# Two-layer gMLP / RG-LRU trunk on eight cores: the last outputs of block 2 dealt out over the tail, the scan states copied by GpSimd, the first weights asked for at once

### What is the reference?

```python
def rms_norm(x, w):  return x * rsqrt(mean(x*x, -1) + 1e-6) * w

# layer A: gMLP over chunks of 128 positions, width 2048, 8 groups
z = rms_norm(x, w0) @ w_in;  u, v, g = split(z, 3)
v = layer_norm(gelu(v)) ;    s = tril(w_s) @ v  + b_s      # per chunk and group
x = x + (gelu(u) * s * silu(g)) @ w_out

# layer B: RG-LRU, width 1536, 12 heads of 128
xb, g = split(rms_norm(x, w1) @ w_in, 2)
xc = causal_conv4(xb)
r, i = sigmoid(xc @ gate_a + ba), sigmoid(xc @ gate_x + bx)  # per head
a = exp(-8 * r * softplus(-lam));  b = sqrt(1 - a*a) * i * xc
h[t] = a[t] * h[t-1] + b[t]                                  # over the sequence
x = x + (h * silu(g)) @ w_out
return rms_norm(x, norm_f_w)
```

### Which lines change?

Five things are edited.

1. Start. POOL no longer waits for x's first block before it asks for the first two weight chunks. SP issues x's fourth block only when the second has landed. ACT begins with a one-column square of a constant (it waits for the constant alone), and its first scaling stands ahead of the second block's square; DVE's takes-out of block 0 stands ahead of block 3's mean.
2. The 36 state copies go from DVE, behind each scan, to POOL, ahead of the product that uses the scan.
3. `OB_LAST`: block 2's eight output units stand at tail offsets 0, 1, 2, 3, 4, 6, 7, 10 (before 0, 0, 1, 1, 2, 2, 2, 3).
4. `PART_LAST` and `FINAL_LAST`: the first parts of the last outputs, the squares, the mean and the scalings of block 2's final norm are placed to match.
5. `B_LAST`: the last block's first two squares of layer B's norm stand one slot later, the scalings of its blocks 0 and 1 in one slot. The `LAG` table only names numbers that stay as they were.

```diff
-OB_LAST = (1, 1, 2, 2, 3, 3, 3, 4)
+OB_LAST = (1, 2, 3, 4, 5, 7, 8, 11)
...
-PART_AT = by_slot((TAIL + (10, 11, 12, 12, 12, 13, 14, 14)[i], i) for i in range(8))
+PART_LAST = (12, 12, 13, 13, 14, 14, 14, 15)
+FINAL_LAST = ((7, 10, 10, 11), (13,), (13, 16, 17, 18))   # before (10, 11, 11, 11), 12, (13, 15, 15, 17)
...
+B_LAST = ((-3, -2, 0, 0), (-2, -2, 1, 1), (0, 0, 1, 1), (-3, 0))
+# before (-4, -3, 0, 0), (-2, -1, 0, 1), (0, 0, 1, 1), -3 and 0
...
         load("A", 0, 0)
         e.dma_start(out=par[:, :], in_=par_d).then_inc(d_par, 16)
-        for j in range(1, 4):
-            load("A", 0, j)
+        load("A", 0, 1)
+        load("A", 0, 2)
+        w.wait_ge(d_x[1], 16)
+        load("A", 0, 3)
...
         def y_product(m):
             w.wait_ge(s_h, m + 1)
+            if m < ALONE:
+                e.tensor_copy(out=hstate[:, m % NCB:m % NCB + 1],
+                              in_=thi_buf(m)[:, 511:512]).then_inc(s_hs, 1)
             w.wait_ge(s_tgb, m + 1)
...
-        w.wait_ge(d_x[FIRST_X], 16)
         for i in range(2):
             load_vw(i)
...
+        w.wait_ge(s_half, 1)
+        e.activation(out=junk[:, 0:1], in_=neg_half[:, 0:1], func=AF.Square).then_inc(s_first, 1)
+        junk_by[:] = [s_first, 1]
         norm_sq("A", 0, 0)
+        norm_scale("A", 0, 0)
         norm_sq("A", 0, 1)
-        norm_scale("A", 0, 0)
...
-        for j in range(4):
-            norm_ms("A", 0, j, 1)
-        for j in range(4):
+        norm_ms("A", 0, 0, 1)
+        norm_ms("A", 0, 1, 1)
+        norm_ms("A", 0, 2, 1)
+        norm_evac("A", 0, 0)
+        norm_ms("A", 0, 3, 1)
+        for j in range(1, 4):
             norm_evac("A", 0, j)
...
                                      op1=ALU.add).then_inc(s_h, 1)
-                if m < ALONE:
-                    w.wait_ge(s_h, m + 1)
-                    e.tensor_copy(out=hstate[:, m % NCB:m % NCB + 1],
-                                  in_=thi_buf(m)[:, 511:512]).then_inc(s_hs, 1)
```

More of the change, by code:

```diff
@@ L81, in tile_slots @@
                     else x_slot(m | 1) + pair, m) for m in range(NB))
+LAG = (0, 1, 1, 3, 1, 4, 5, 2, 3, 3, 4, 6)
 X_AT = tile_slots(0, 0)
[L85 to L88, removed]
+XCB_AT = tile_slots(LAG[0], single=1)
+RI_AT = tile_slots(LAG[1], single=LAG[7])
+EXP_AT = tile_slots(LAG[2], pair=LAG[8])
+GB_AT = tile_slots(LAG[3], pair=LAG[9])
 ROOTS = 3
-SQ_AT = by_slot((x_slot(m + ROOTS - 1 - m % ROOTS) + 1 if m >= ALONE else x_slot(m | 1) + 3, m) for m in range(NB))
-SCAN_AT = tile_slots(4, pair=4)
-Y_AT = tile_slots(5, pair=6)
+SQ_AT = by_slot((x_slot(m + ROOTS - 1 - m % ROOTS) + LAG[4] if m >= ALONE else x_slot(m | 1) + LAG[8], m) for m in range(NB))
+SCAN_AT = tile_slots(LAG[5], pair=LAG[10])
+Y_AT = tile_slots(LAG[6], pair=LAG[11])
 G_END = x_slot(NB - 1) + 8
 OB_K = (9, 9, 11, 13, 14, 15, 15, 16)
-OB_LAST = (1, 1, 2, 2, 3, 3, 3, 4)
+OB_LAST = (1, 2, 3, 4, 5, 7, 8, 11)
 def ob_slot(tb, i):
@@ L108 @@
 PARTS = (HALF, 9, 10, 11, 12)
-PART_AT = by_slot((TAIL + (10, 11, 12, 12, 12, 13, 14, 14)[i], i) for i in range(8))
-FSQ_AT = by_slot((ob_slot(tb, 7) + 2 + j // 2 if tb < 2 else TAIL + (10, 11, 11, 11)[j], (tb, j))
+PART_LAST = (12, 12, 13, 13, 14, 14, 14, 15)
+PART_AT = by_slot((TAIL + PART_LAST[i], i) for i in range(8))
+FINAL_LAST = ((7, 10, 10, 11), (13,), (13, 16, 17, 18))
+FSQ_AT = by_slot((ob_slot(tb, 7) + 2 + j // 2 if tb < 2 else TAIL + FINAL_LAST[0][j], (tb, j))
                  for tb in range(3) for j in range(4))
-FMS_AT = {ob_slot(tb, 7) + 4 if tb < 2 else TAIL + 12: tb for tb in range(3)}
-FSC_AT = by_slot((ob_slot(tb, 7) + 4 + j if tb < 2 else TAIL + (13, 15, 15, 17)[j], (tb, j))
+FMS_AT = {ob_slot(tb, 7) + 4 if tb < 2 else TAIL + FINAL_LAST[1][0]: tb for tb in range(3)}
+FSC_AT = by_slot((ob_slot(tb, 7) + 4 + j if tb < 2 else TAIL + FINAL_LAST[2][j], (tb, j))
                  for tb in range(3) for j in range(4))
@@ L126 @@
 B_NORM = ((-3, 0, 1, 1), (3, 3, 6, 6), (5, 6, 6, 6))
-NSQ_AT = norm_slots(A_NORM[0], B_NORM[0], (-4, -3, 0, 0))
-NSC_AT = norm_slots(A_NORM[1], B_NORM[1], (-2, -1, 0, 1))
-NT_AT = norm_slots(A_NORM[2], B_NORM[2], (0, 0, 1, 1))
+B_LAST = ((-3, -2, 0, 0), (-2, -2, 1, 1), (0, 0, 1, 1), (-3, 0))
+NSQ_AT = norm_slots(A_NORM[0], B_NORM[0], B_LAST[0])
+NSC_AT = norm_slots(A_NORM[1], B_NORM[1], B_LAST[1])
+NT_AT = norm_slots(A_NORM[2], B_NORM[2], B_LAST[2])
 NMS_AT = dict([(SLOTS * (tb + 1) + 1, ("B", tb, 0, 4)) for tb in range(3)]
               + [(SLOTS * (tb - 1) + 29, ("A", tb, 0, 4)) for tb in range(1, 4)]
-              + [(SLOTS * 4 - 3, ("B", 3, 0, 2)), (SLOTS * 4 + 0, ("B", 3, 2, 2))])
+              + [(SLOTS * 4 + B_LAST[3][0], ("B", 3, 0, 2)), (SLOTS * 4 + B_LAST[3][1], ("B", 3, 2, 2))])
 class Waits:
@@ L182 @@
 GATES_AT = 32
-FIRST_X = 0
 X_AFTER = (7, 8, 11, 11)
@@ L394, in build_program @@
     s_const = sem("s_const")
+    s_half = sem("s_half")
+    s_first = sem("s_first")
     s_mask = sem("s_mask")
@@ L730, in y_product @@
                             in1=tg_buf(m)[:, :], op=ALU.mult).then_inc(s_y, 1)
-        e.memset(neg_half[:, :], -0.5)
+        e.memset(neg_half[:, :], -0.5).then_inc(s_half, 1)
         e.memset(ident[:, :], 0.0).then_inc(s_const, 1)
```

### What does the profiler show before the change?

One profiled execution on the slowest core, in us unless ns is written; L12 is line 12 of the kernel. 1 busy time (PEld: TensorE's weight loads), 2 busy tenths in 40 slices (PEclk: granted clock), 3 DMA queues, 4 the chain that ended last, 5 costly groups with the idle time before them and its releaser, 6 DMA issues.

```text
span 861.1 us, 14918 instructions; the slowest of 8 cores (851.4 to 861.1 us)
## 1 busy us (share of the span) xinstructions
PE 779.5 (91%) x4708; PEld 456.3 (53%) x4708; DVE 577.4 (67%) x891; ACT 479.2 (56%) x743; POOL 361.0 (42%) x321
## 2 busy tenths in 40 slices
PE   2999999898998999899998999999998999996882
PEld 1444468443444576556443477466544468762452
DVE  1376552467677874657798875456799776569977
ACT  4333421563878753464865774536667665268852
POOL 4005441103666543014574645103555755125672
PEclk8999999999999999999999999999999999999997
DMA  9999999998779799788979689897979883700004
GB/s 169 187 157 154 198 154 188 168 160 122 105 141 181 108 176 173 152 144 117 131 144 219 100 148 194 142 190 110 153 106 218 122 186 43 107 1 0 1 25 172
DMA packets 100013, 117.70 MB, mean 137 GB/s; under 512 B 2400, under 2 KB 94432, under 8 KB 99936
## 3 DMA queue, kind: packets, MB, share of 16 engines
q0 software_dynamic: 78816, 79.43, 67.0%
q1 hardware_dynamic: 21120, 37.30, 14.0%
HBM read 181.48 MB, written 14.68 MB: 228 GB/s over the span
## 4 chain that ended last, share of the span: by engine, by line
PE 45%; DVE 20%; DMA 11%; issue 11%; ACT 8%; POOL 3%; DVEq 1%; ACTq 0%; SPq 0%; POOLq 0%
PE ps L910 11%; PE ps L957 7%; PE ps L877 7%; PE ps L888 6%; PE ps L927 5%; PE ps L935 4%; DVE THI L1499 4%; DVE XC L1441 4%; DMA x<-xa 4%; DMA vw<-a_pk 3%; DMA stg<-a_pk 3%; DVE GU L1399 3%; PE ps L862 2%; DVE TH L1395 2%; DMA xa<-x 2%
## 5 line engine op out<-in xcount | busy, mean ns | idle before, releaser
L888 PE MATMUL ps<-hTA,stg 128*128 128x512 bf16 x1024 | 234.5, 383 | 9.7 <-DVE TH L1395 7.2
L888 PEld LDWEIGHTS ps<-hTA,stg 128*128 128x128 bf16 x1024 | 99.1, 99 | 127.1 <-issue 17.5
L783 POOL TENSOR_TENSOR vn<-TH,GU 128x512 bf16<-128x512 f32 x64 | 86.1, 1346 | 130.3 <-DVE TH L1406 130.3
L1441 DVE SCALAR_TENSOR_TENSOR XC<-ps,par_sb,XC 128x511 f32<-128x511 f32 x144 | 107.8, 749 | 15.5 <-DVE XC L1433 0.5
L910 PE MATMUL ps<-stg,vn 128*128 128x256 bf16 x1024 | 115.6, 272 | 2.1 <-POOL vn L783 2.1
L910 PEld LDWEIGHTS ps<-stg,vn 128*128 128x128 bf16 x1024 | 99.8, 98 | 16.1 <-issue 2.5
L927 PE MATMUL ps<-hTB,winB 128*128 128x512 bf16 x384 | 90.7, 379 | 7.9 <-DVE XC L1441 6.0
L935 PE MATMUL ps<-hTB,winB 128*128 128x512 bf16 x384 | 90.7, 388 | 2.0 <-DVE TG L1468 1.7
L693 POOL DMA_DIRECT2D stg<-a_pk x56 | 52.1, 933 | 75.9 <-PE ps L877 37.4
L798 POOL TENSOR_TENSOR AQ<-AT 128x512 f32<-128x512 f32 x42 | 48.7, 1176 | 75.9 <-ACT AT L1109 75.9
L1362 DVE BATCH_NORM_STATS2 stats<-vn 128x6 f32<-128x512 bf16 x64 | 42.6, 687 | 49.1 <-ACT vn L1134 49.0
(11 more groups left out here) (126 smaller groups left out, 1184.0 us busy)
## 6 DMA issues: line engine op xcount, KB each, us to landing
stg<-a_pk POOLq DMA_DIRECT2D x56, 1024.0 KB, 13.9
xa<-x SPq DMA_DIRECT2D x32, 512.0 KB, 9.3
stg<-b_out POOLq DMA_DIRECT2D x12, 768.0 KB, 12.4
x<-xa SPq DMA_DIRECT2D x12, 512.0 KB, 10.6
winB<-b_in POOLq DMA_DIRECT2D x4, 1536.0 KB, 38.4
out<-xa SPq DMA_DIRECT2D x12, 512.0 KB, 7.3
vw<-a_pk POOLq DMA_DIRECT2D x4, 1024.0 KB, 21.7
xs<-x SPq DMA_DIRECT2D x4, 512.0 KB, 8.7
```

Source lines behind the costliest of these rows:

```text
L783: e.tensor_tensor(out=vn[:, :, cc * 128:(cc + 1) * 128], in0=TH[cc % 2][:, :].rearrange("p (j t) -> p j t", j=4), in1=GU[cc % 2][:, :].rea ...
L888: ins = e.matmul(b[:, :], lhsT=wt[:, h, dk, n0:n0 + 128], rhs=hTA[:, dk, :], start=(dk == 0), stop=(dk == 7))
L1441: ins = e.scalar_tensor_tensor(out=xc_buf(m)[:, sh:512], in0=x_bank(m)[:, 0:512 - sh], scalar=par[:, P_CW + t * 12 + c:P_CW + t * 12 + c + 1],
```

### How fast was the old version?

| what | us |
|---|---|
| median of 3 runs (865.08 to 867.73) | 865.5 |
| the profiled execution, its own time | 862.67 |
| its span on the slowest core (core 5) | 861.1 |
| spans of the eight cores | 851.4 to 861.1 |
| PE busy in the span | 779.5 (91%) |
| DVE busy | 577.4 (67%) |
| ACT busy | 479.2 (56%) |
| POOL busy | 361.0 (42%) |

### What was expected?

No engine bounds the kernel everywhere (TensorE busy 779.5 of 861.1 us, VectorE 577.4). Start -1.0, copies -3.0 and tail -9.7 sum to -13.7, giving a median of 852 us; own range 847.5 to 856, eight in ten 846 to 860.

### What happened to the run time?

The edit saved 1.3% of the run time.

| | median, us | ratio to the kernel before on the same chip, 95% |
|---|---|---|
| before | 866.62 | |
| changed kernel | 855.19 | 0.9867 [0.9834, 0.99] |
| changed kernel again, another chip | 851.41 | 0.9874 [0.9846, 0.9903] |

What follows compares the result with a forecast made beforehand.

Steps and rivals of the forecast that it cites:

- Start: Kernel start: earlier requests bring the third weight chunk about 1 us sooner; -1.0 us, between 0 and -4.2.
- 0.84 us that earlier requests can fill: Kernel start: DMA slack in 6 to 8 us and the next two, 0.36 x 2 + 0.06 x 2.
- The three signs named: Kernel start: first chunk requests near 2 us, first v matmul near 18.5, third chunk near 37 without several us of waiting.
- Copies: State copies moved from VectorE to GpSimd: -3.0 us, between 0 and -7.9, at no cost on GpSimd.
- a copy takes at least 0.22 us out of VectorE: VectorE behind each scan: 36 copies are 7.9 us, the 22 on the chain 4.8, somewhat over half counted.
- two copies of 0.2 [...] go into that. So 0: GpSimd at each pair of products: two copies fit into the 1.62 us idle behind the pair, costing 0.
- the chain would go back to TensorE between pairs: Mixed stages: one reason to count only somewhat over half of the copies' 4.8 us on the chain, giving -3.0.
- Tail: Tail: dealt-out output units and moved norm work end the last scan 9.7 us sooner, between -3 and -13.
- the first unit's removal: Head of the tail: one output unit fewer ahead of the transposes frees TensorE 2.62 us sooner; half, 1.3, counted.
- The rival that ScalarE would bound the tail (857): Tail: ScalarE's waits stay, three squares add 3.7 instead of 0.4; gain 8.4, time 857 us; chance 0.20.
- neither the tail nor the copies pay: Tail and copies: output units lengthen each slot, copies were in slack; only the start is left, 864.5 us; chance 0.07.
- the copies cost a full product: Layer A's loop: each GpSimd copy costs 1.25 us, 16 us over 18 pairs; slower, 868 us; chance 0.05.

Runs made afterwards that it cites:

- the late copies: Kernel before with the 36 state copies still on VectorE but both behind both scans of a pair: 857.84 us, 0.9943 of before.
- the doubled ones: Kernel before with the state copies on GpSimd, each preceded by a second copy into a spare cell: 862.56 us, 0.9999 of before.
- the first two experiments: Kernel before with only the tail's part of the change: 854.48 us, 0.992; kernel before with only the state copies moved to GpSimd: 859.21, 0.9969.

### Why was the forecast nearly right, and where it was not?

- **Start: -1.0 forecast, 0 measured.** The failing step is "0.84 us that earlier requests can fill". What an earlier request buys is seen in the window of 2 to 18 us, with DMA share and GB/s at the end; before:

```profile
2.00:18.00 16.00, 3.50 (x16) 2.92 (x16) 3.10 (x8) 10.24 (x15) 7.62 (x10) 0.97 1.02 201
```

  and after:

```profile
2.00:18.00 16.00, 3.88 (x16) 3.14 (x16) 1.75 (x5) 7.45 (x13) 3.64 (x5) 1.00 1.05 205
```

  Times 16 us, the rates are 3.22 and 3.28 MB, nearly the same; the slack at 6 to 8 us was still there after (share 0.63, 0.64 before). The first v matmul stands at 19.4 in the eight-core mean of both, and over all fourteen profiled executions at 18.9 with the new start (six) and 18.8 with the old (eight). The nearest reading is that the chunks took the place of x blocks in the same stream, as the fourth block came 4.3 us later. The three signs named did come on this core (requests at 2.03, first v matmul at 18.72, no wait for the third chunk), but on one core each, and the whole time didn't follow. The start's edits were only run together: whether early requests without the held fourth block, and so without second requests 4.3 us later, would pay is not shown.
- **Copies: -3.0 forecast, -2.7 by ratio, -2.0 in the middle.** The sum came out near by luck, as its two terms were both too small and nearly cancel. VectorE's: "a copy takes at least 0.22 us out of VectorE" was read from the scan's end, but without a copy the next instruction starts before that end, and the rows give 0.30; the 22 on the chain are 6.7, not 4.8. Of these 4.4 was worth it (5.3 by the ratios), two thirds to four fifths, where the forecast had 3.0. GpSimd's: "two copies of 0.2 [...] go into that. So 0" was wrong; this part is +2.4. Five of 18 pairs had no idle, and the 1.62 behind four others is no room: it begins when GpSimd ends, since VectorE's gating product ends 0.55 after GpSimd's product. The durations were right: 0.178 in the median for the 0.2 taken. But 11 of the 36 took 0.63 to 1.02: each of these began while a VectorE operation on SBUF operands ran and ended within 0.05 of its end. The Trainium skill's GPSIMD Engine Reference, section Performance versus the Vector engine, would by its ratio have made a copy an estimated 0.30. The row decides, and 0.178 is much nearer VectorE's 0.154. The advice of the same section of the Trainium skill to keep elementwise work on VectorE fits all the same: behind both scans the copies cost VectorE no more than they cost GpSimd.
- **What caps the copies' gain** is perhaps TensorE. In the kernels with the copies as before, TensorE has 45 to 48% of the chain that ended last; with single copies on GpSimd 52 to 61%. But it is 49 to 52% with the late copies, which bring no less, and 51% with the doubled ones, which bring nothing. So this is argued, not shown. The forecast had said the chain would go back to TensorE between pairs, without a price.
- **Tail: -9.7 forecast, -8.3 measured** (108.8 to 100.5; -8.0 with the tables alone), the mechanism as laid out. Step by step, on the profiled cores:

| step | before | forecast | after |
|---|---|---|---|
| end of layer A's last output (732.77; after 733.21) to first x product | 10.7 | 9.4 | 9.8 |
| first x product to taps of tile six | 37.45 | 29.7 | 30.4 |
| taps of tile six to taps of the last tile | 36.25 | 36.6 | 36.9 |
| last taps to the last scan's end | 24.2 | 23.1 | 23.2 |
| sum | 108.6 | 98.8 | 100.4 |

  TensorE's x product of the fifth tile ended 22.6 us after the first began (765.66), forecast 22.7. Of the 0.7 missed behind it, a scan of 2.06 in place of 1.28 is the whole: the first scan, at 770.29, ran beside GpSimd's product. The row was there before too, and the forecast had priced every scan at 1.28:

```profile
777.78 2.06 DVE L1499 TENSOR_TENSOR_SCAN THI<-AT,hstate,THI 128x512 f32<-128x512 f32 x1
```

  The other 0.4 is the start of the tail: I had given the first unit's removal half of 2.62; it brought 0.9.
- **The rival that ScalarE would bound the tail (857) did not come about.** ScalarE is busy 31.16 of 36 us where it was 29.32, and VectorE beside it 32.84 against 32.62. Tile six to the last tile is 36.9 with three more squares and residuals, 0.3 over the forecast, not the 3.3 more that the rival asks. That neither the tail nor the copies pay, or that the copies cost a full product, is excluded by the first two experiments.
- **Sum:** -13.7 forecast, -11.5 measured. The start is 1.0 of the difference and the tail 1.4 (the scan and the head of the tail above); the copies' two errors nearly cancel. What the parts leave over is within the intervals.

### What carries over to other kernels?

Idle time of an engine inside a loop is not room for more work: see what ends it and from where it is counted, at every pass and not at one. Then double the added work once, which prices it better than any laying-out. A small operation between two long ones can cost more than it lasts (here 0.30 for 0.154); try it behind both before it is moved to another engine. Output units that stand ahead of a tail's first tiles are better dealt out one to a tile (6.0 us here). Where VectorE and GpSimd run side by side, take the row of the same pair, not the engine's usual duration. Earlier requests brought nothing here, where the DMA engines were already carrying the same bytes.

### What did the runs show of the hardware?

- VectorE operations whose operands all lie in SBUF took longer where a GpSimd product was already running when they began. In the kernel before, of the 36 scans ahead of the tail, the ten that began during such a product took 1.87 to 2.35 us and ended 1.07 or 1.08 after it; the other 26 took 1.27 or 1.28. Operations that read one operand from PSUM (`TH<-TH,ps`) kept their 0.67 to 0.69 beside GpSimd too, all 23 times. In the changed kernel's tail a GpSimd product (`L804`) stands at 770.23 and 806.74:

```profile
770.23 1.05 POOL L804 TENSOR_TENSOR GU<-AT 128x512 f32<-128x512 f32 x1 [4.18 <-ACT AT L1115]
...
806.74 1.04 POOL L804 TENSOR_TENSOR far<-AT 128x512 f32<-128x512 f32 x1 [1.51 <-ACT AT L1115]
```

  The scan beside the first took 2.06, the cast beside the second 1.05 where others take 0.43; a scan with no such product beside it (776.82) took 1.28.
- A one-column copy on GpSimd is 0.18 us, but where a VectorE scan, gating product or gated input is already running it lasts until that ends: 0.64 (six times) or 1.02 (five times of 36).
- Cores of one launch differ by over 1%, with the same work. Spans and mean granted clock of one execution (the full kernel with late copies, old start):

```profile
core 0: 844.1 us, clock 0.990
core 1: 840.2 us, clock 0.985
core 2: 850.0 us, clock 0.980
core 3: 840.1 us, clock 0.992
```

  Between cores 2 and 3, the lower mean clock is 17.0 against 6.7 us not granted (0.020 x 850.0, 0.008 x 840.1), a difference of 10.3 where the spans differ by 9.9. Core 1 with 0.985 is as fast as core 3, so the clock isn't all of it. This is why one core's trace can't price a change of 1%.
